# A gated recurrence in chunks of 128 tokens instead of 64, on eight cores

**Trace summary.** How to read it: one execution, slowest core, us unless ns; L and a number is a source line. 1 busy time by engine, 2 the same in 40 slices (tenths; PEclk the granted TensorE clock), 3 DMA queues, 4 the chain that set the end, 5 groups by cost and what they waited for, 6 DMA issues and landing times.

```text
span 967.7 us, 17121 instructions; the slowest of 8 cores (964.6 to 967.7 us)
## 1 busy us (share of the span) xinstructions
PE 921.7 (95%) x5216; PEld 448.7 (46%) x5216; DVE 501.0 (52%) x909; ACT 422.6 (44%) x739; POOL 153.3 (16%) x311
## 2 busy tenths in 40 slices
PE   4898999999999989999999999999999999999995
PEld 1444565455456434444444444444444444444444
DVE  4368678597676877677773222442222342222377
ACT  4678877877778654554651111001111001111343
POOL 5123333223223231000020000000000000000000
PEclk9999999999999999999999999999999999999998
DMA  8995498564562895200256221312122221000036
GB/s 166 188 205 138 66 141 256 83 88 101 116 88 37 118 170 76 39 2 1 44 74 101 45 40 27 51 28 41 24 44 44 41 38 21 1 0 1 1 122 227
DMA packets 41557, 74.87 MB, mean 77 GB/s; under 512 B 3968, under 2 KB 9856, under 8 KB 41344
## 3 DMA queue, kind: packets, MB, share of 16 engines
q0 software_dynamic: 25488, 45.82, 32.0%
q1 hardware_dynamic: 15984, 27.96, 9.3%
HBM read 109.48 MB, written 9.44 MB: 123 GB/s over the span
## 4 chain that ended last, share of the span: by engine, by line
PE 83%; DMA 6%; DVE 5%; issue 3%; ACT 2%; SPq 1%; DVEq 0%; POOL 0%; ACTq 0%; POOLq 0%
PE PS L946 31%; PE PS L522 15%; PE PS L468 10%; PE PS L826 5%; PE PS L612 5%; PE PS L916 4%; PE PS L481 3%; DMA X<-xT 3%; DVE H L1354 2%; DMA W<-wu 1%; PE PS L716 1%; DMA XVT<-kvs 1%; DVE X L1794 1%; PE PS L555 1%; PE PS L734 1%
## 5 line engine op out<-in xcount | busy, mean ns | idle before, releaser
L946 PE MATMUL PS<-HTF,W 128*128 128x512 bf16 x1408 | 304.9, 379 | 0.7 <-DVE HTF L1354 0.7
L946 PEld LDWEIGHTS PS<-HTF,W 128*128 128x128 bf16 x1408 | 137.7, 98 | 167.2 <-issue 1.4
L1319 ACT ACTIVATE GS<-PS 128x512 f32<-128x512 f32 x88 | 52.5, 597 | 345.2 <-PE PS L946 345.2
L1815 POOL DMA_DIRECT2D W<-wu x174 | 93.2, 546 | 554.3 <-PE PS L946 186.6
L1765 DVE TENSOR_TENSOR HID<-PS,GS 128x512 bf16<-128x512 f32 x88 | 60.9, 692 | 230.2 <-PE PS L946 229.2
L468 PE MATMUL PS<-H,W 128*128 128x512 bf16 x576 | 137.5, 382 | 6.6 <-DVE H L1354 5.4
L522 PE MATMUL PS<-HID,W 128*128 128x512 bf16 x480 | 103.9, 379 | 0.0
L1441 DVE TENSOR_TENSOR X<-PS,X 128x512 f32<-128x512 f32 x96 | 66.0, 690 | 72.2 <-PE PS L522 59.2
L468 PEld LDWEIGHTS PS<-H,W 128*128 128x128 bf16 x576 | 53.6, 98 | 69.0 <-issue 15.3
L522 PEld LDWEIGHTS PS<-HID,W 128*128 128x128 bf16 x480 | 47.0, 98 | 56.6
L1824 POOL TENSOR_SCALAR SGB<-ST,LG 128x128 bf16<-128x128 f32 x112 | 46.0, 411 | 96.2 <-DVE ST L1477 86.4
(11 more groups left out here) (145 smaller groups left out, 1047.4 us busy)
## 6 DMA issues: line engine op xcount, KB each, us to landing
W<-wu POOLq DMA_DIRECT2D x158, 256.0 KB, 5.9
X<-xT SPq DMA_DIRECT2D x12, 1024.0 KB, 13.0
yT<-X SPq DMA_DIRECT2D x6, 1024.0 KB, 4.4
W<-wu POOLq DMA_DIRECT2D x16, 224.0 KB, 3.4
X<-xT SPq DMA_DIRECT2D x8, 256.0 KB, 8.1
yT<-X SPq DMA_DIRECT2D x8, 256.0 KB, 2.2
T<-pos SPq DMA_DIRECT2D x4, 256.0 KB, 6.1
MEMX<-memT SPq DMA_DIRECT2D x1, 1024.0 KB, 37.7
```

What stands on the lines that cost most here:

```text
L946: mm = pe.matmul(M.PS[pb][:, :], lhsT=w[:, c * 128:(c + 1) * 128], rhs=M.HTF[g][:, c, :], start=c == 0, stop=c == 7)
L1319: act.activation(out=M.GS[pair % 2][:, :], in_=M.PS[pa][:, :], func=AF.Silu).then_inc(*T["act_gate"].tick())
L1815: pool.dma_start(out=dst, in_=M.wu[unit_of(key), :, 0:n]).then_inc(*T["w%d" % s].tick())
```

**Starting point.**

- time, median of 3 runs: 969.29 us (968.8 to 969.84)
- span of the profiled execution, slowest core: 967.7 us
- TensorE (PE) busy over the span: 921.7 us, 95%
- VectorE (DVE) / ScalarE (ACT) / GpSimd (POOL) busy: 501.0 / 422.6 / 153.3 us
- PE in the chain that ended last: 83% of the span
- PE busy between 200 and 250 us: 48.69 us, granted clock 1.00
- PE busy between 60 and 100 us: 34.53 of 40 us
- waits of PE before `hg_U` for VectorE's `EB` copy, 60 to 400 us: 1.7 us in 3 waits, the longest 0.7 us
- waits of PE for VectorE's `H` before projections, 60 to 400 us: 2.6 us in 7 waits
- matmuls of `hg_O` on states (128x64), 60 to 400 us: 124

**Computes.**

```python
f = lb + (1.0 - lb) * jax.nn.sigmoid(f_logit)
log_f, key, qf, vf = jnp.log(f), 1.0 - f, jax.nn.silu(q), i
def step(state, inp):                       # one chunk: qc, kc, vc, gc = log_f
    b = jnp.cumsum(gc, axis=2)
    o_inter = jnp.einsum('bhtd,bhde->bhte', qc * jnp.exp(b), state)
    rel = b[:, :, :, None, :] - b[:, :, None, :, :]
    decay = jnp.exp(jnp.where(causal[:, :, None], rel, -jnp.inf))
    scores = jnp.einsum('bhtd,bhsd,bhtsd->bhts', qc, kc, decay)
    o_intra = jnp.einsum('bhts,bhse->bhte', scores, vc)
    b_last = b[:, :, -1:, :]
    k_dec = kc * jnp.exp(b_last - b)
    new_state = jnp.exp(b_last[:, :, 0, :])[..., None] * state + jnp.einsum('bhsd,bhse->bhde', k_dec, vc)
    return new_state, o_inter + o_intra
```

**Modification.** A chunk is now 128 tokens, four to a group instead of eight. The prefix sum of the logs is taken relative to the middle of the chunk: a sum over the first 64 logs is written in an extra column ahead of each chunk (129 columns) and the scan subtracts it. The decay from one chunk to the next is a product of two columns (`DEC`). State updates go from eight products over 64 tokens to four over 128; the products of `hg_O` on states go from 64 to 128 columns each. For the scores of the first 64 queries of a chunk, GpSimd multiplies the first 64 keys into a separate buffer (`KE`, `hg_early`), whose weights are read with the next block beside them, so that `hg_A` has eight products of 64 columns instead of four of 128. The carried-over state is scaled with the others. `hg_early` stands ahead of a half's first six weight loads in GpSimd's program.

```diff
     new = run(O_HG, nc.sbuf_usable_end - base)
     M.TH = [new("TH%d" % i, [128, G], F32) for i in range(2)]
     M.SQ = [new("SQ%d" % i, [128, G], F32) for i in range(2)]
-    M.LG = [new("LG%d" % i, [128, G], F32) for i in range(2)]
-    M.EN = [new("EN%d" % i, [128, G], F32) for i in range(2)]
     M.RO = [new("RO%d" % i, [128, G], F32) for i in range(2)]
     M.SG = [new("SG%d" % i, [128, G], F32) for i in range(2)]
+    M.EN = [new("EN%d" % i, [128, 4, 129], F32) for i in range(2)]
+    M.LG = [new("LG%d" % i, [128, 4, 129], F32) for i in range(2)]
     M.VR = [new("VR%d" % i, [128, G], BF16) for i in range(2)]
     M.QT = [new("QT%d" % i, [128, G], BF16) for i in range(2)]
     M.KT = [new("KT%d" % i, [128, G], BF16) for i in range(2)]
     M.KD = [new("KD%d" % i, [128, G], BF16) for i in range(2)]
-    M.ST = [new("ST%d" % i, [128, 128], F32) for i in range(4)]
+    M.KE = [new("KE%d" % i, [128, 5, 64], BF16) for i in range(2)]
+    M.ST = [new("ST%d" % i, [128, 128], F32) for i in range(3)]
     M.SC = [new("SC%d" % i, [128, 128], F32) for i in range(4)]
-    M.SGB = [new("SGB%d" % i, [128, 7, 128], BF16) for i in range(2)]
-    M.SGC = [new("SGC%d" % i, [128, 128], BF16) for i in range(4)]
+    M.SGB = [new("SGB%d" % i, [128, 4, 128], BF16) for i in range(2)]
     M.AT = [new("AT%d" % i, [128, 2, G], F32) for i in range(2)]
     M.RA = new("RA", [128, 256], F32)
     assert 2 * O_HTF == 2 * O_HG + 32768
...
@@ -650,12 +651,9 @@
         pe.wait_ge(*P.kd[j].full(("kdt", i)))
         pe.wait_ge(*P.vr[j].full(("v", i)))
         pe.wait_ge(*PS[6].take(("u", i)))
-        pe.wait_ge(*PS[7].take(("u", i)))
-        for c in range(8):
-            q, hf = divmod(c, 2)
-            pr = slice(hf * 64, (hf + 1) * 64)
-            mm = pe.matmul(M.PS[6 + hf][:, q * 128:(q + 1) * 128], lhsT=M.KD[j][pr, q * 128:(q + 1) * 128],
-                           rhs=M.VR[j][pr, q * 128:(q + 1) * 128], start=True, stop=True)
+        for q in range(4):
+            mm = pe.matmul(M.PS[6][:, q * 128:(q + 1) * 128], lhsT=M.KD[j][:, q * 128:(q + 1) * 128],
+                           rhs=M.VR[j][:, q * 128:(q + 1) * 128], start=True, stop=True)
         mm.then_inc(*T["pe_hg"].tick(("u", i)))
         P.kd[j].back(("kdt", i), T["pe_hg"])
 
@@ -663,12 +661,16 @@
         j, xb = i % 2, hg_bank(i)
         pe.wait_ge(*P.qt[j].full(("qt", i)))
         pe.wait_ge(*PS[xb].take(("a", i)))
+        pe.wait_ge(*P.ke[j].full(i))
         for q in range(4):
-            mm = pe.matmul(M.PS[xb][:, q * 128:(q + 1) * 128], lhsT=M.KT[j][:, q * 128:(q + 1) * 128],
-                           rhs=M.QT[j][:, q * 128:(q + 1) * 128], start=True, stop=True)
+            pe.matmul(M.PS[xb][:, q * 128:q * 128 + 64], lhsT=M.KE[j][:, q:q + 2, :].rearrange("p a b -> p (a b)"),
+                      rhs=M.QT[j][:, q * 128:q * 128 + 64], start=True, stop=True)
+            mm = pe.matmul(M.PS[xb][:, q * 128 + 64:(q + 1) * 128], lhsT=M.KT[j][:, q * 128:(q + 1) * 128],
+                           rhs=M.QT[j][:, q * 128 + 64:(q + 1) * 128], start=True, stop=True)
         mm.then_inc(*T["pe_hg"].tick())
         PS[xb].fill(("a", i), T["pe_hg"])
         P.kt[j].back(("kt", i), T["pe_hg"])
+        P.ke[j].back(i, T["pe_hg"])
 
     def hg_O(i):
         g, hd = divmod(i, 4)
@@ -676,17 +678,12 @@
         pe.wait_ge(*P.kt[j].full(("am", i)))
         pe.wait_ge(*PS[xb].take(("o", i)))
         for q in range(4):
-            inter = [c for c in (2 * q, 2 * q + 1) if c > 0 or g > 0]
+            carried = q > 0 or g > 0
             mm = pe.matmul(M.PS[xb][:, q * 128:(q + 1) * 128], lhsT=M.VR[j][:, q * 128:(q + 1) * 128], rhs=M.KT[j][:, q * 128:(q + 1) * 128],
-                           start=True, stop=False)
-            for c in inter:
-                if c == 0:
-                    st = M.SGC[hd][:, :]
-                    pe.wait_ge(*T["pool_state"].at((i - 4, 7)))
-                else:
-                    st = M.SGB[j][:, c - 1, :]
-                    pe.wait_ge(*T["pool_state"].at((i, c - 1)))
-                mm = pe.matmul(M.PS[xb][:, c * 64:(c + 1) * 64], lhsT=st, rhs=M.QT[j][:, c * 64:(c + 1) * 64], start=False, stop=c == inter[-1])
+                           start=True, stop=not carried)
+            if carried:
+                pe.wait_ge(*T["pool_state"].at((i, q)))
+                mm = pe.matmul(M.PS[xb][:, q * 128:(q + 1) * 128], lhsT=M.SGB[j][:, q, :], rhs=M.QT[j][:, q * 128:(q + 1) * 128], start=False, stop=True)
         mm.then_inc(*T["pe_hg"].tick(("o", i)))
         PS[xb].fill(("o", i), T["pe_hg"])
         P.kt[j].back(("am", i), T["pe_hg"])
...
@@ -1069,14 +1067,14 @@
         act.wait_ge(*P.lg[j].take(i))
         act.wait_ge(*T["dve_state"].at((i - 2, "eb")))
         act.wait_ge(*T["act_gate"].at(("key", i)))
-        act.activation(out=M.LG[j][:, :], in_=M.TH[j][:, :], func=AF.Ln, scale=-1.0, bias=1.0).then_inc(*T["act_gate"].tick(("ln", i)))
+        act.activation(out=M.LG[j][:, :, 1:129], in_=M.TH[j][:, :].rearrange("p (q t) -> p q t", q=4), func=AF.Ln, scale=-1.0, bias=1.0).then_inc(*T["act_gate"].tick(("ln", i)))
 
     def hg_exp(i):
         j = i % 2
         act.wait_ge(*T["dve_scan"].at(("b", i)))
         act.wait_ge(*P.en[j].take(i))
-        act.activation(out=M.EN[j][:, :], in_=M.LG[j][:, :], func=AF.Exp, scale=-1.0).then_inc(*T["act_gate"].tick(("r", i)))
-        act.activation(out=M.LG[j][:, :], in_=M.LG[j][:, :], func=AF.Exp).then_inc(*T["act_gate"].tick(("p", i)))
+        act.activation(out=M.EN[j][:, :, :], in_=M.LG[j][:, :, :], func=AF.Exp, scale=-1.0).then_inc(*T["act_gate"].tick(("r", i)))
+        act.activation(out=M.LG[j][:, :, :], in_=M.LG[j][:, :, :], func=AF.Exp).then_inc(*T["act_gate"].tick(("p", i)))
 
     def hg_v(i):
         j = i % 2
@@ -1116,6 +1114,7 @@
     def att_sq(hp):
         act.wait_ge(*P.at[hp % 2].full(hp))
         act.wait_ge(*P.en[1].take(("aq", hp)))
+        act.wait_ge(*T["pool_gate"].at(2 * hp + 1))
         act.activation(out=M.AQ[:, :, :], in_=M.AT[hp % 2][:, :, :], func=AF.Square).then_inc(*T["act_sq"].tick())
         P.en[1].fill(("aq", hp), T["act_sq"])
 
...
@@ -1454,32 +1453,28 @@
         j, xb = i % 2, hg_bank(i)
         dve.wait_ge(*PS[xb].full(("a", i)))
         dve.tensor_tensor(out=M.KT[j][:, :].rearrange("p (a b) -> p a b", a=4), in0=M.PS[xb][:, :].rearrange("p (a b) -> p a b", a=4),
-                          in1=M.MBLK.unsqueeze(1).broadcast_to([128, 4, 128]), op=ALU.mult).then_inc(*T["dve_mask"].tick())
+                          in1=M.MCUR.unsqueeze(1).broadcast_to([128, 4, 128]), op=ALU.mult).then_inc(*T["dve_mask"].tick())
         PS[xb].back(("a", i), T["dve_mask"])
         P.kt[j].fill(("am", i), T["dve_mask"])
 
-    def hg_rec(i, c0, c1):
+    def hg_rec(i, c):
         t, j, hd = T["dve_state"], i % 2, i % 4
-        for c in range(c0, c1):
-            src = M.SC[hd] if c == 0 else M.ST[(c - 1) % 4]
-            dst = M.SC[hd] if c == 7 else M.ST[c % 4]
-            decay = M.EB[:, hd:hd + 1] if c == 0 else M.LG[j][:, c * 64 - 1:c * 64]
-            if c == 0:
-                dve.wait_ge(*T["pe_hg"].at(("u", i)))
-            else:
-                dve.wait_ge(*t.at((i, c - 1)))
-            if c == 7:
-                dve.wait_ge(*T["pool_state"].at((i - 4, 7)))
-            elif c >= 4:
-                dve.wait_ge(*T["pool_state"].at((i, c - 4)))
-            elif c == 0:
-                dve.wait_ge(*T["pool_state"].at((i - 1, 6)))
-            dve.scalar_tensor_tensor(out=dst[:, :], in0=src[:, :], scalar=decay,
-                                     in1=M.PS[6 + c % 2][:, (c // 2) * 128:(c // 2 + 1) * 128], op0=ALU.mult, op1=ALU.add).then_inc(*t.tick((i, c)))
-        if c1 == 8:
+        src = M.SC[hd] if c == 0 else M.ST[c - 1]
+        dst = M.SC[hd] if c == 3 else M.ST[c]
+        if c == 0:
+            dve.wait_ge(*T["pe_hg"].at(("u", i)))
+            dve.wait_ge(*t.at(("dec", i)))
+        else:
+            dve.wait_ge(*t.at((i, c - 1)))
+        if c == 3:
+            dve.wait_ge(*T["pool_state"].at((i, 0)))
+        else:
+            dve.wait_ge(*T["pool_state"].at((i - 1, c + 1)))
+        dve.scalar_tensor_tensor(out=dst[:, :], in0=src[:, :], scalar=M.DEC[j][:, c:c + 1],
+                                 in1=M.PS[6][:, c * 128:(c + 1) * 128], op0=ALU.mult, op1=ALU.add).then_inc(*t.tick((i, c)))
+        if c == 3:
             PS[6].back(("u", i), t)
-            PS[7].back(("u", i), t)
-            dve.tensor_copy(out=M.EB[:, hd:hd + 1], in_=M.LG[j][:, 511:512]).then_inc(*t.tick((i, "eb")))
+            dve.tensor_copy(out=M.EB[:, hd:hd + 1], in_=M.LG[j][:, 3, 128:129]).then_inc(*t.tick((i, "eb")))
 
     def hg_og(i):
         j, xb, hd = i % 2, hg_obank(i), i % 4
@@ -1504,20 +1499,28 @@
         j, t = i % 2, T["dve_gate"]
         dve.wait_ge(*T["act_gate"].at(("p", i)))
         dve.wait_ge(*P.kt[j].take(("kt", i), ("am", i - 2)))
```

(101 more changed lines are left out.)

**Outcome.** The kernel needs nearly the same time, 0.32% more.

The changed kernel takes 972.67 us, median of 6 runs, against 969.12 us for the kernel before, run beside it. The ratio is 1.0032, with a 95% interval of 1.0018 to 1.0046, so the change costs about 3.1 us (3.5 us between the medians).

What follows compares the result with a forecast made beforehand. The prediction took TensorE to bound the mixer and summed 2.4 + 4 + 1.7 + 1 = 9 us of gain, taken as 8 because some would meet other waits. It forecast 961.3 us, range 957 to 966.

Steps and rivals of the forecast that it cites:

- An update: Mixer, per head and group: eight update products at 0.33 us become four of 128 rows at 0.23 us.
- the scores: Mixer, per head and group: scores become eight products of 64 columns at 0.33 us, 0.10 us more than before.
- The saving of 0.15 us on each of 16 outputs: Mixer outputs without waits: twelve products at 0.61 us become eight of 128 columns at 0.46 us.
- 0.15 forecast: Net TensorE work saved per head and group over updates, scores and output: 0.15 us, 16 times, 2.4 us in all.
- The holds by late states: First output of a half, held by GpSimd's states: 0.66 us saved in perhaps six halves, about 4 us.
- The waits for the end of the state chain: Second head's update product waiting for VectorE's state chain: 1.7 us in three places should vanish.
- The step that failed: VectorE loses four updates per head, gains a reduction and two tiny products: some 1.8 us less per half.
- The early keys on GpSimd: Early keys hold weight loads until the previous half's exponentials are done, still well ahead of use.
- The half after 60 us: Only half where VectorE's saving becomes time: TensorE waits 2.6 us there for normed inputs; gain about 1 us.
- The rival named in the prediction: Late weight loads cost TensorE about 1.5 us in each of eight halves, giving 973 us; slower had chance 0.05.

**Why the prediction was wrong.**

It took TensorE to bound the mixer and counted what its stream loses: less time in the products, and waits that vanish. That part came out nearly in full, in part by luck. An update takes 0.22 us (0.23 was forecast) and the scores 0.23 (0.33). The saving of 0.15 us on each of 16 outputs was not there: it took 0.61 us for the price of an output without waits, but where nothing holds it up an output of twelve products took 0.46 us in the kernel before, and one of eight takes 0.44 to 0.45. The two errors nearly cancel, 0.11 us saved per head against 0.15 forecast. The holds by late states were real: the first output of the half near 227 us takes 0.60 us instead of 1.27, and outputs in the seven halves ahead of the tail take 3.5 us less together. The waits for the end of the state chain went from 1.7 us to none. These three add up to about 7 us (1.8, 3.5 and 1.7). With the two side costs below taken out, the kernel takes 963.7 us, 4.9 us less than before; its mean core is 6.8 us ahead, and at the first output of the tail 8.0 us. So most of the gain of about 8 us was real on TensorE.

**The step that failed** is the one on VectorE: that it loses 1.8 us of work per half, and that the only question is where TensorE turns this into gain. The sum over a half was right in sign, though too large (VectorE's busy time fell by 7.4 us in all, 0.9 us a half, and by 11.6 us without the early keys on GpSimd), and it hid two places. The saved state updates stand at the start of a half, where VectorE waits for TensorE anyway: its wait there grew from 17.7 to 23.4 us. The added reduction (0.41 us), the scan's wait for it and the decay products stand in the middle, between the logs and the rotary and attention products that free the banks TensorE needs next. Put alone into the kernel before (with four GpSimd products held back that would have collided with a scan), this work costs 5.5 us; with the reduction alone taken out of the changed kernel the time falls from 972.7 to 967.7 us and TensorE's waits for rotary products from 3.7 us to none. This is the main cause of the measured outcome, 972.7 us instead of 961.3: the reduction in the middle of a half costs 5.0 us by the medians (4.4 by the ratios), against a net loss of 3.1 to 3.5.

**The early keys on GpSimd** were looked at only as something that delays weight loads. Those loads were on time: TensorE's total wait for them did not grow (1.5 us before, 1.0 after, mean of the cores). What was missed is that the early keys run beside VectorE's products of the same tiles. VectorE's product that forms the keys took 2.27 us instead of 0.68 in the last half, and the one that forms the queries 1.17 us three times per core. Without the early keys both are back at 0.68 and the kernel takes 969.9 us, 2.8 less (2.1 by the ratios). With only the last two early-key products moved to another place in GpSimd's program, the key product is back too and TensorE's wait for the copy behind it falls from 2.0 to 0.4 us, though the time falls by no more than 0.9 us. The Trainium skill says it outright ("SBUF — State Buffer", section "Who interferes with whom"): a VectorE instruction with two SBUF inputs contends with a GpSimd instruction that reads SBUF. The trace agrees: key and query products and the scan have two such inputs and were stretched. That section adds that an instruction outside the two-port modes with at most one SBUF input does not contend; the trace agrees there too: the reduction, with one such input, took 0.40 us, its usual time, when it ran beside the first of GpSimd's four squares of the memory tokens.

**The half after 60 us** was to give 1 us, since TensorE waits there 2.6 us for normed inputs. It gave nothing: that wait is 2.6 us in the changed kernel too (60 to 400 us, slowest core), the wait for a rotary product in the same half grew from 0.8 to 2.0 us, and the last exponential of that half comes 0.3 us later than before.

**The size of the gain** was also taken too large at its end: with both side costs out, 8.0 us at the tail's first output became 6.6 us at its second, since the reload of the cross-attention values arrives 10 us after the end of an output projection (10.1 in the changed kernel, 10.3 before), and TensorE waits for it. Behind this wait, and behind the one for the copy that the stretched key product delays, it was granted the lower clock (0.50, 1.2 of 2.4 GHz) for a while, on seven of eight cores somewhere between 310 and 370 us, on one before; in the mean of the cores that is 4.7 us at the lower level, which costs an estimated 2.4 us at most (half of it).

The rival named in the prediction was that weight loads come late, 1.5 us in each of eight halves, 973 us. That is close to the 972.7 us measured, but by coincidence: those waits were 1.0 us in total.

**What to carry to other kernels.**

A saving and a cost on an engine that is not the bottleneck do not cancel by their sum: look up, for each, whether the bottleneck engine waits for what stands behind it. Here a reduction of 0.41 us per head in the middle of a half cost 5.0 us, about as much as four fewer updates of 0.34 us per head brought by ending two kinds of waits (an estimate from 1.7 us of waits for the state chain and 3.5 us of held outputs). Work given to GpSimd has to be placed by what VectorE does at that moment, not only by whether GpSimd is free; two instructions moved in its program took a wait of 1.6 us off TensorE, though only 0.9 us, not clear of noise, off the kernel. Where waits for several engines stand one behind another, what one gives back the next can take. Take the cost of an output, or of anything else, from a place where nothing holds it up: one row of 0.61 us was not such a place, one of 0.46 was. And a margin of half a microsecond between two engines in a trace is a warning: a small change elsewhere can close it.

**What the runs showed of the hardware.**

- A scan of 1.23 us took 5.63 when it had begun 0.5 us ahead of four GpSimd products of SBUF tiles, the squares of the memory tokens (4.03 us together; the kernel before with the added VectorE work): it ended 1.1 us after them, not between them. The key product of 0.68 us, begun 0.35 us ahead of two GpSimd products (1.36 us together), took 2.27 us. So the instruction that had begun first was the one held up. Where GpSimd had begun first, VectorE was held less: a query product that began 0.1 to 0.4 us behind an early-key product took 1.17 us instead of 0.68, and a scan that began 0.8 us behind the first of the four squares took 1.50 instead of 1.23, while the squares took 5.47 us instead of 4.39. The section of the Trainium skill named above has it that the shared ports are an exclusive lock and that the order of issue decides who blocks; the starts of the records do not show that order, though starts on GpSimd are rough. These lines of the changed kernel (core 5) show a reduction that is not stretched beside the squares, and a scan that is:

```profile
83.53 5.47 POOL L1854 TENSOR_TENSOR MQ<-MEMX 128x512 bf16<-128x512 f32 x4
```

```profile
83.81 0.40 DVE L1520 TENSOR_REDUCE LG<-LG 128x4 f32<-128x256 f32 x1
84.31 1.50 DVE L1522 TENSOR_TENSOR_SCAN LG<-RST,LG 128x516 f32<-128x516 bf16 x1
```

- After the wait of 3.39 us in the tail, the eight products of an output took 0.85 us from start to start instead of the 0.44 they take elsewhere. The stretches of core 5 show why (us, PE busy, PEld, DVE, ACT, POOL, granted clock, DMA share, GB/s; first the changed kernel, then the kernel before):

```profile
350.00:354.00 4.00, 0.61 (x6) 0.22 (x4) 1.17 (x3) 1.05 (x2) 0.00 (x0) 0.82 1.00 209
354.00:356.00 2.00, 2.00 (x6) 0.73 (x5) 0.38 (x1) 0.59 (x1) 0.00 (x0) 0.50 0.99 218
356.00:358.00 2.00, 2.00 (x12) 1.28 (x11) 0.98 (x2) 0.59 (x1) 0.24 (x1) 0.50 0.52 173
358.00:360.00 2.00, 2.00 (x8) 0.72 (x7) 1.00 (x3) 1.19 (x2) 0.87 (x2) 0.65 0.54 75
```

```profile
351.00:353.00 2.00, 2.00 (x5) 0.66 (x6) 0.57 (x2) 0.58 (x1) 0.00 (x0) 0.50 1.13 201
353.00:355.00 2.00, 2.00 (x18) 1.07 (x17) 1.08 (x2) 0.58 (x1) 0.03 (x1) 0.70 0.80 184
```

  TensorE was busy for 0.61 of 4 us, then fully, and for all of the next 4 us it was granted 0.50, the lower of its two levels (1.2 of 2.4 GHz). It was back in full at 360 us. In the kernel before, with a wait of 2.18 us, it was 0.50 from 351 to 353 us and 0.70 from 353 to 355, and 1.00 after that. From the end of the wait, that is an estimated 5.8 us at the lower level now and 3.3 before, taking each stretch as a mix of the two levels. Part of what the tail gives back is this.
- Products of 64 columns follow each other at 0.03 us, half the 0.056 of those with 128 columns, although each has its own 128x128 weights.
